# Hybrid recurrent, attention and expert block: order of two ScalarE steps in the attention loop

## The diff under test

In the loop over units, ScalarE's copy of the transposed attention of unit u-1 is moved from ahead of the exponentials of unit u to behind them. The waits move with it; nothing else is changed.

```diff
             for u in range(NT * NH + 1):
                 h, i = u // NT, u % NT
-                if u >= 1:
-                    act.wait_ge(attn_tr, u)
-                    if u >= 2:
-                        act.wait_ge(mixed, u - 1)
-                    w = ((u - 1) % NT + 1) * P
-                    nc.scalar.activation(attn_t[:, 0:w], bank[6][:, 0:w], ACT.Copy).then_inc(attn_t_ready, 1)
                 if u < NT * NH:
 
                     act.wait_ge(max_ready, u + 1)
...
                         nc.scalar.activation(prob[u % 2][k][:, 0:(i + 1) * P], bank[2 + 2 * (u % 2) + k][:, T - (i + 1) * P:T],
                                              ACT.Exp, bias=unit_stats[:, u % 2, 2 + k:3 + k], scale=HC ** -0.5,
                                              accum_out=unit_stats[:, u % 2, 4 + k:5 + k]).then_inc(prob_ready, 1)
+                if u >= 1:
+                    act.wait_ge(attn_tr, u)
+                    if u >= 2:
+                        act.wait_ge(mixed, u - 1)
+                    w = ((u - 1) % NT + 1) * P
+                    nc.scalar.activation(attn_t[:, 0:w], bank[6][:, 0:w], ACT.Copy).then_inc(attn_t_ready, 1)
                 if u >= 2 * NT and i == 0:
                     head_out(h - 2)
                 if u < NT * NH and i == 0:
```

## The program it belongs to

```python
def block(args):                       # one block of 128 queries, all heads
    q_blk, blk = args
    scores = jnp.einsum('bhcqd,bhckd->bhcqk', q_blk.astype(jnp.float32), kt) * scale
    q_chunk = (blk * Q_BLOCK + jnp.arange(Q_BLOCK)) // CHUNK
    mask = key_chunk[None, :] <= q_chunk[:, None]
    scores = jnp.where(mask, scores, -jnp.inf)
    p = jax.nn.softmax(scores, axis=-1)
    attn = p[:, :, 0] - lam * p[:, :, 1]
    return jnp.einsum('bhqk,bhkv->bhqv', attn, vt)
```

## Where the time went without the edit

| what | value |
|---|---|
| median of three runs | 1468.2 us (1467.59 to 1472.23) |
| the profiled execution: its time | 1467.59 us |
| the profiled execution: its span | 1465.8 us |
| TensorE matmul busy | 1321.2 us (90%) |
| VectorE busy | 879.6 us (60%) |
| ScalarE busy | 601.9 us (41%) |
| granted TensorE clock, mean | 0.964 |
| attention loop, stretch 312 to 470 us: TensorE / VectorE / ScalarE busy | 146.88 / 118.60 / 94.19 us |

### One profiled run, no edit

How to read it: one execution, slowest core, us unless ns; L and a number is a source line. 1 busy time by engine, 2 the same in 40 slices (tenths; PEclk the granted TensorE clock), 3 DMA queues, 4 the chain that set the end, 5 groups by cost and what they waited for, 6 DMA issues and landing times.

```text
span 1465.8 us, 22049 instructions
## 1 busy us (share of the span) xinstructions
PE 1321.2 (90%) x6117; PEld 728.0 (50%) x6117; DVE 879.6 (60%) x1836; ACT 601.9 (41%) x845; POOL 209.2 (14%) x379
## 2 busy tenths in 40 slices
PE   1899999999998899997999999897999999899592
PEld 0677778876666676444333333333333333333141
DVE  6545776677776442667665666454556565465067
ACT  0446352346665221221355555444455555355300
POOL 1000000001111000001222222212222222121012
PEclk9999999999999999998899999999999999899887
DMA  8612446621111444154786899999999999993392
GB/s 308 199 58 86 144 152 220 218 70 45 43 58 48 154 144 143 53 203 154 262 311 230 327 340 373 378 386 371 398 374 323 361 348 345 379 397 127 109 384 94
DMA packets 131009, 334.05 MB, mean 228 GB/s; under 512 B 16154, under 2 KB 55187, under 8 KB 129939
## 3 DMA queue, kind: packets, MB, share of 16 engines
q1 hardware_dynamic: 111762, 283.11, 53.2%
q0 software_dynamic: 19200, 50.36, 9.4%
HBM read 322.93 MB, written 31.46 MB: 242 GB/s over the span
## 4 chain that ended last, share of the span: by engine, by line
PE 33%; DMA 11%; DVE 3%; issue 2%; SPq 1%; ACT 1%; POOL 0%; ACTq 0%; DVEq 0%; POOLq 0%
PE bank L1030 19%; DMA gu<-in_we_up 10%; PE bank L1050 9%; PE bank L1018 3%; PE bank L1009 1%; PE bank L1038 1%; SPq L526 1%; DMA y_all<-y_rows 1%; PE bank L1083 1%; DMA down<-in_we_down 1%; DVE y_sum L1908 1%; ACT down_use L1294 1%; DVE y_sum L1912 0%; DVE x L1913 0%; DVE stats L1915 0%
## 5 line engine op out<-in xcount | busy, mean ns | idle before, releaser
L1030 PE MATMUL bank<-gu_use,x_t 128*64 128x512 f32 x1664 | 380.1, 611 | 0.0
L1854 DVE COPY gu_use<-gu 128x1024 f32 x416 | 270.2, 709 | 83.3 <-DMA gu<-in_we_up 44.3
L1030 PEld LDWEIGHTS bank<-gu_use,x_t 128*64 128x64 f32 x1664 | 117.6, 140 | 217.9 <-issue 217.0
L1050 PE MATMUL bank<-down_use,act_t 128*64 128x512 f32 x832 | 191.6, 603 | 4.8 <-ACT down_use L1294 4.8
L1294 ACT ACTIVATE down_use<-down 128x2048 f32 x104 | 193.2, 1912 | 0.0
L763 PE MATMUL bank<-h_hi,w_lo 128*128 128x512 f32 x448 | 185.4, 414 | 4.0 <-DVE w_lo L1423 3.9
L765 PE MATMUL bank<-h_hi,w_hi 128*128 128x512 f32 x448 | 176.0, 393 | 0.0
L764 PE MATMUL bank<-h_lo,w_hi 128*128 128x512 f32 x448 | 176.0, 393 | 0.0
L1423 DVE TENSOR_TENSOR w_lo<-stream,w_hi 128x1024 fp32r<-128x1024 f32 x72 | 87.8, 1222 | 115.5 <-ACT w_hi L1103 115.4
L664 POOL DMA_INDIRECT y_rows<-y_item,y_index x52 | 52.9, 1018 | 466.9 <-ACT y_item L1320 444.2
L1818 DVE TENSOR_TENSOR pick<-slot_id,places 128x512 fp32r<-128x512 f32 x53 | 36.7, 693 | 129.4 <-POOL columns L676 129.2
(11 more groups left out here) (280 smaller groups left out, 1597.5 us busy)
## 6 DMA issues: line engine op xcount, KB each, us to landing
gu<-in_we_gate SPq DMA_DIRECT2D x128, 512.0 KB
gu<-in_we_up SPq DMA_DIRECT2D x128, 512.0 KB
down<-in_we_down SPq DMA_DIRECT2D x64, 1024.0 KB
stream<-in_w_in SPq DMA_DIRECT2D x28, 1024.0 KB, 5.1
ada_w<-in_w_ada POOLq DMA_DIRECT2D x8, 2048.0 KB, 9.4
y_all<-y_rows SPq DMA_DIRECT2D x8, 2048.0 KB, 13.9
ada_first<-in_w_ada SPq DMA_DIRECT2D x8, 1024.0 KB, 16.0
stream<-in_p_rnn SPq DMA_DIRECT2D x4, 1024.0 KB, 5.8
```

Of the source, the lines that this page charges most:

```text
L1030: last = nc.tensor.matmul(bank[item.par][rows, :], x_t[:, k, rows], gu_use[h][:, :, k, :], start=(k == 0), stop=(k == KD - 1))
L1050: last = nc.tensor.matmul(bank[5 + half][rows, :], act_t[:, f, rows], down_use[h][:, f, cols], start=(f == 0), stop=(f == FE - 1))
L1854: last = V.tensor_copy(gu_use[h][:, b, ks, :], gu[:, bass.ds(slot, 1), b, ks, :].rearrange("p o k n -> p (o k) n"))
```

## Timing with the edit

The kernel now needs 0.68% more time.

The kernel became slower: 1476.3 us (median of ten runs, 1467.35 to 1482.88) beside 1464.13 us for the kernel before (also ten runs). The ratio is 1.0068 with a 95% interval of 1.0049 to 1.0088; on 1464.13 us that is 10.0 us (7.2 to 12.9). The two medians of ten alone are 12.2 us apart.

What follows compares the result with a forecast made beforehand. The prediction took TensorE to set the pace in the attention loop (146.88 of 158 us busy). Delays of 2.7 us less 0.6 recovered gave 2.1 us a head, 17 us over 8 heads: 1485 us, range 1475 to 1497.

Steps and rivals of the forecast that it cites:

- The cause: Attention loop: the product of unit u-1 with the values now waits for the maxima and exponentials of unit u; 2.7 us a head.
- The step that failed most: Attention loop at i = 3: table load and exponentials ahead of the copy start the product about 1.7 us later.
- what comes back: TensorE's 8 waits for the combined attention ahead of the widest transposes: about half of 1.3 us recovered, 0.6 us a head.
- The late copy at i = 0: Attention loop at i = 0: the moved copy was forecast to delay the product by nothing.
- The other two terms: Attention loop: the product starts about 0.3 us later at i = 1 (narrower tiles) and about 0.7 us later at i = 2.
- The delay reaching the end: Stages behind the attention loop: fed by TensorE or by loads waiting for its progress, so all 17 us should reach the end.
- The other outcome: Attention loop: all 10.4 us of waits vanish, delayed products fit the gaps, about 1460 us; chances faster 0.06, same 0.07.

## Afterwards

### Why the direction was right and the size too large

The forecast was 17 us slower, to 1485 us; the kernel became 10.0 us slower (7.2 to 12.9 us), at 1476.3 us. That this median lies inside the stated 1475 to 1497 us is luck in part: 10.0 us on 1464.13 us make 1474.1 us, just outside.

**The cause.** The product of each unit with the values waits for a copy on ScalarE, and the change put the two exponentials of the next unit ahead of that copy. The loop from first to last product grew from 154.1 to 163.2 us. With the copy held only until VectorE's maxima were ready, and the exponentials behind it, the loop took 155.9 us and the kernel was unchanged (1.0003, interval 0.9982 to 1.0024). The 1.8 us by which this loop is longer are one wait that grew at i = 0 (TensorE idle for 1.28 instead of 1.06 us before the widest transposes), a wait that the changed kernel no longer has; the steps with i = 1, 2 and 3 (i is the query block of the unit whose exponentials are taken) kept their time. So the lateness of the products comes with the exponentials' place, and not with the wait for the maxima alone. That part of the forecast was right.

**The terms.** The forecast counted, for each head, delays of 0.3 us at i = 1, 0.7 at i = 2, 1.7 at i = 3, none at i = 0, and 0.6 us given back. Measured between products: +0.22, +0.57, +1.23 and -0.88 us, 1.14 instead of 2.1 us.

- The step that failed most is i = 3, too large by 0.47 us a head, 3.8 us in all. Its 1.7 us was worked out as if the i = 2 step kept its old order, and was then added to the 0.7 us of i = 2. With the order changed at i = 3 alone the step did grow by 1.73 us. With all steps changed, the exponentials of i = 2 (with the change at i = 3 alone they kept ScalarE busy for 1.12 us behind that step's copy) run ahead of that step's copy and no longer between the two copies, so ScalarE needs 5.51 us from one copy to the next and not 6.63. The two delays share this time; they are not two terms of a sum. Counted on from the late end of the i = 2 copy (398.74 by the forecast's own working), with 2.84 us for gate and weight split, 2.76 us for table load and exponentials and 0.49 us for the copy, the i = 3 copy would have ended at 404.83. That is 1.95 us behind the product's old start of 402.88, about 1.3 us beyond the 0.7 us of i = 2, near the 1.23 us measured.
- The second miss is what comes back: 0.88 us a head, not 0.6. The forecast took TensorE's waits before the widest transposes as 1.3 us each and let half come back, since VectorE starts later as well. But 1.3 us is the mean of unequal waits: seven of 1.06 us and one of 3.03 us behind the last unit. The seven went whole, and the last shrank to 2.01 us. With the change at i = 3 alone the i = 0 step shrank by 1.02 us. The late copy at i = 0, which the forecast put at nothing, costs 0.14 us, as the kernel with every step but i = 3 changed shows; 1.02 less 0.14 is the 0.88. The half was assumed and not followed through the rows.
- The other two terms were 0.13 and 0.08 us a head too large, 1.7 us together.

**The delay reaching the end.** The loop's 9.1 us lies within the 7.2 to 12.9 us of the whole kernel, so nothing shows that a later stage gives it back. In the two profiles the expert stage's first matmul came 10.7 us later (699.4 and 710.1 us) but the span was only 7.3 us longer. From that matmul to the end of the span the six profiles of this study took 761.6 us (behind a loop of 161.2 us) to 770.1 us (behind one of 159.7 us), so this pair's 3.4 us is within what that stretch varies by.

**The other outcome.** The way to a time that is not slower was that all 10.4 us of waits vanish and the late products fit into gaps. The first half nearly came true (8.4 us vanished). The second did not: after the change TensorE's matmuls waited 11.1 us for the copy, where this wait had been 0.7 us. The 2.3 us by which TensorE's idle time grew in the loop are the smaller part of the delay; by the profile the other 6.8 us are overlap between matmuls that a late start loses, 0.15 to 0.27 us at each product.

### What to carry to other kernels

When two steps trade places on an engine that is not the bottleneck, follow that engine from one handed-over result to the next, through a whole period of the loop, before adding up delays: work moved ahead of one result also leaves the interval before the following one, so neighbouring delays share time. Ask, too, which wait the earlier step removes; here it gave back 0.88 of the 2.0 us that the late copies cost. Count a late start by when the work starts, not by the idle time alone: what overlapped before is lost with it. And one exponential ahead of the copy instead of two cost nothing measurable in the kernel's time (0.9996, interval 0.9976 to 1.0015), though its loop read 1.9 us longer in the profile, so an order between two engines' needs can be split inside a group of instructions.

### What the runs showed of the hardware

The load of the exponential's table does not wait for the maxima that the exponentials wait for. In the changed kernel it ran from 407.93 to 409.21 us, while the maxima became ready at 408.98; the exponential began at 409.23. The Trainium skill's page "ScalarE: Activation LUTs", section "What ACT_TABLE_LOAD costs", gives about 1283 ns for the load and about 1380 ns for a drain on top. The trace agrees on the load (1.28 us) and shows no drain: the instruction before ended at 407.91, 0.02 us ahead of the load, and the next began 0.02 us behind it.

In all six profiles TensorE was idle for 1.36 us before the loop's first scores, with the same program on the engines up to that point, and yet the granted clock of 308 to 312 us was 1.00 before the change and 0.57 after it, which is part of that stretch at the lower of the two levels, 1.2 GHz instead of 2.4. Matmuls of 128x512 behind it read 0.63 us instead of 0.40, and the first product came 1.5 us later after the first scores. Of the six profiles three show it (0.83 over 306 to 316 us) and three do not (1.00), so a single pair of profiles can differ by this much; why the clock fell in some and not in others stays open.
